# First projection by column parts, convolution output between MLP blocks, and a split last tile in a two-layer trunk

**Profiler page.** One profiled execution on the slowest core, in us unless ns is written; L12 is line 12 of the kernel. 1 busy time (PEld: TensorE's weight loads), 2 busy tenths in 40 slices (PEclk: granted clock), 3 DMA queues, 4 the chain that ended last, 5 costly groups with the idle time before them and its releaser, 6 DMA issues.

```text
span 1509.5 us, 20646 instructions; the slowest of 8 cores (1496.9 to 1509.5 us)
## 1 busy us (share of the span) xinstructions
PE 1484.6 (98%) x7160; PEld 681.7 (45%) x7160; DVE 626.3 (41%) x1062; ACT 560.7 (37%) x907; POOL 268.4 (18%) x468
## 2 busy tenths in 40 slices
PE   6999999999999999999999999999999999999997
PEld 3444444444444444444444454444444444444443
DVE  1068850200876850201632798111047679111047
ACT  3345156045122265055064542730732223730720
POOL 2227311111011111011011561210200111200100
PEclk9999999999999999999999999999999999999999
DMA  8968658889159498086479665984842876850402
GB/s 182 147 134 164 151 96 142 133 144 133 38 92 146 79 152 131 24 125 106 73 153 165 122 159 100 145 133 83 138 72 49 123 122 107 138 85 1 64 28 84
DMA packets 101925, 168.38 MB, mean 112 GB/s; under 512 B 50872, under 2 KB 50872, under 8 KB 101824
## 3 DMA queue, kind: packets, MB, share of 16 engines
q0 software_dynamic: 49104, 126.11, 53.4%
q1 hardware_dynamic: 52720, 40.96, 11.2%
HBM read 254.86 MB, written 8.39 MB: 174 GB/s over the span
## 4 chain that ended last, share of the span: by engine, by line
PE 98%; DMA 1%; ACT 0%; issue 0%; DVE 0%; POOL 0%; DVEq 0%; ACTq 0%; POOLq 0%
PE ps L612 48%; PE ps L584 48%; PE ps L777 1%; DMA xres<-x 1%; PE ps L521 1%; PE ps L600 0%; ACT t L937 0%; ACT xT L526 0%; DVE scrB L552 0%; POOL wsm L457 0%; DVE xball L493 0%; DVE st L537 0%; DVE xres L956 0%; ACT H L941 0%; ACT xball L562 0%
## 5 line engine op out<-in xcount | busy, mean ns | idle before, releaser
L584 PE MATMUL ps<-xT,wsm 128*128 128x512 bf16 x2816 | 624.2, 382 | 2.7 <-ACT rs L541 2.7
L612 PE MATMUL ps<-wbig,H 128*128 128x512 bf16 x2816 | 618.1, 380 | 0.0
L584 PEld LDWEIGHTS ps<-xT,wsm 128*128 128x128 bf16 x2816 | 276.6, 98 | 337.5 <-issue 22.8
L612 PEld LDWEIGHTS ps<-wbig,H 128*128 128x128 bf16 x2816 | 274.9, 98 | 327.3 <-issue 8.9
L937 ACT ACTIVATE t<-ps 128x512 f32<-128x512 f32 x256 | 152.8, 597 | 333.6 <-PE ps L584 333.1
L457 POOL DMA_DIRECT2D wsm<-wsm x192 | 103.4, 540 | 514.2 <-PE ps L584 413.1
L951 DVE SCALAR_TENSOR_TENSOR xres<-xres,ps 128x512 f32<-128x512 f32 x64 | 44.0, 688 | 361.6 <-PE ps L612 361.6
L941 ACT ACTIVATE H<-t 128x512 bf16<-128x512 f32 x248 | 156.4, 631 | 22.4
L465 POOL DMA_DIRECT2D wbig<-wbig x120 | 65.7, 547 | 532.4 <-PE ps L584 217.7
L956 DVE TENSOR_TENSOR xres<-xres,ps 128x512 f32<-128x512 f32 x64 | 43.8, 685 | 271.2 <-PE ps L612 271.2
L612 PE MATMUL ps<-wbig,xT 128*128 128x512 bf16 x512 | 119.1, 382 | 0.0
(11 more groups left out here) (76 smaller groups left out, 556.8 us busy)
## 6 DMA issues: line engine op xcount, KB each, us to landing
wbig<-wbig POOLq DMA_DIRECT2D x120, 512.0 KB, 7.0
wsm<-wsm POOLq DMA_DIRECT2D x192, 256.0 KB, 5.7
xres<-x SPq DMA_DIRECT2D x20, 512.0 KB, 5.6
lnc<-rows SPq DMA_DIRECT2D x17, 512.0 KB, 6.6
out<-scrB SPq DMA_DIRECT2D x16, 512.0 KB, 2.7
xres<-xball POOLq DMA_DIRECT2D x8, 512.0 KB, 7.3
xres<-scrA POOLq DMA_DIRECT2D x8, 512.0 KB, 4.9
xres<-x POOLq DMA_DIRECT2D x4, 512.0 KB, 17.8
```

Of the source, the lines that this page charges most:

```text
L584: ins = e.matmul(psum[bk][:], w[kc], xT[:, kc, tb * 512:(tb + 1) * 512], start=(kc == 0), stop=(kc == 7))
L612: ins = e.matmul(psum[bk][:], src[:, kc, tt * 128:(tt + 1) * 128], wbig[slot][:, ent0 + kc, :], start=(kc == 0 and opened is None), stop=( ...
```

**Starting point.**

| what | value |
|---|---|
| time before | 1502.54 us, median of 3 runs (1501.29 to 1504.94) |
| the profiled execution's own time | 1510.99 us |
| its span | 1509.5 us on the slowest core (1496.9 to 1509.5 us over the cores) |
| median span of cores 0 to 3, of cores 4 to 7 | 1499.4 us, 1508.7 us |
| granted TensorE clock of these, share of full speed | 0.998, 0.990 |
| TensorE matmul busy (PE) | 1484.6 us, 98% |
| VectorE (DVE), ScalarE (ACT), GpSimd (POOL) busy | 626.3, 560.7, 268.4 us |
| chain that ended last: PE | 98%, of it L612 48% and L584 48% |

**Task.**

```
# x: (8, 2048, 1024) float32; alpha = 4 ** 0.25
for i in range(2):
    if i == 0:                                    # mixer A: spatial gating
        h = gelu(x @ w_in + b_in)                 # 1024 -> 4096
        u, v = h[..., :2048], h[..., 2048:]
        v = layer_norm(v)                         # then mixed over blocks of 128 positions
        v = einsum('gts,bnsgc->bntgc', masked w_s, v) + b_s
        mix = (u * v) @ w_out + b_out             # 2048 -> 1024
    else:                                         # mixer B: gated convolution
        b, c, g = split(x @ w_in)                 # 1024 -> 3 * 1024
        mix = (b * causal_depthwise_conv3(c * g)) @ w_out
    x = layer_norm(alpha * x + mix)
    x = layer_norm(alpha * x + square(relu(x @ w1)) @ w2)   # 1024 -> 4096 -> 1024
```

**Patch.**

- The first phase of the first half is `f_start` instead of `f_phase`. It has 6 blocks in its first group. Three of them are computed in column parts while tokens arrive (0 to 256, 256 to 384, 384 to 512). For tokens 512 to 1023 the 6 blocks each hold an open PSUM bank and take one tile of 128 columns after the other.
- In every other `f_phase` the first group has 8 blocks in place of 7, there are 8 `wsm` buffers, and the first two blocks of tb = 1 are computed in two parts (512 to 896, then 896 to 1024), with the last transposes between.
- In layer B the output projection and layer norm of tiles 6 and 7 are recorded after the first and second block of the MLP's first phase, not ahead of it. The layer norm's constants are loaded after that phase.
- The last 512 output columns of the very last tile are computed in two halves of 256, with statistics by 256 columns, and its layer norm and its store by 512 columns.

```
-NSM = 7
+NSM = 8
+KEEP_B = 2
-G0 = 7
+G0 = 8
+G_START = 6
...
+        def end_columns(tt, slot):
+
+            for c0 in (0, 256):
+                bk = next_bank()
+
+                def mm(e, c0=c0, bk=bk):
+                    ins = None
+                    for kc in range(16):
+                        ins = e.matmul(psum[bk][:, 0:256], H[:, kc, tt * 128:(tt + 1) * 128],
+                                       wbig[slot][:, kc, c0:c0 + 256], start=(kc == 0), stop=(kc == 15))
+                    return ins
...
+                z = xres[:, tt, 512 + c0:768 + c0]
+                P.add("dve", lambda e, z=z, bk=bk: e.tensor_tensor(z, z, psum[bk][:, 0:256], op=ALU.add),
+                      reads=[("ps", bk), ("xres", tt, 1)], writes=[("xe", c0)], cost=0.4)
+
+        def end_ln(tt):
...
+            for i in range(4):
+                P.add("dve", lambda e, i=i: e.bn_stats(st[s][:, i, :], z[:, i * 256:(i + 1) * 256]), reads=[keys[i]],
+                      writes=[("st", s, i)], cost=0.35)
...
+            for q in range(2):
+                cl = slice(q * 512, (q + 1) * 512)
+                P.add("dve", lambda e, cl=cl: e.scalar_tensor_tensor(
+                    out=scrB[o][:, cl], in0=z[:, cl], scalar=rs[s][:], in1=lnc[:, 1, cl], op0=ALU.mult, op1=ALU.add),
+                    reads=zk[q] + [("rs", s), "lnc_b"], writes=[("B", o, q)], cost=0.69)
+                P.add("sp", lambda e, cl=cl: e.dma_start(out=out_ap[r0:r0 + 128, cl], in_=scrB[o][:, cl]),
+                      reads=[("B", o, q)], is_dma=True, stream=("out", 2 + q), cost=0.4, xfer=0.26)
...
-        def f_phase(blocks, evac):
+        def f_phase(blocks, evac, meanwhile=()):
             for gi, grp in enumerate(f_groups(len(blocks), G0)):
                 slots = {i: use_sm(blocks[i]) for i in grp}
                 for tb in range(2):
+                    opened = {}
+                    if gi == 0 and tb == 1:
+                        for i in grp[:2]:
+                            opened[i] = next_bank()
+                            part_F(slots[i], opened[i], 512, 896)
+                        flush_T()
                     for k, i in enumerate(grp):
-                        bk = gemm_F(slots[i], tb)
+                        if i in opened:
+                            bk = opened[i]
+                            part_F(slots[i], bk, 896, 1024)
+                        else:
+                            bk = gemm_F(slots[i], tb)
                         evac(i, tb, bk, gi == 0 and tb == 0)
-                        if gi == 0 and tb == 0 and k in (1, 2, 3, 4):
-                            flush_T(keep=max(0, len(pend_T) - 1))
-                            if todo_x:
-                                cast_x(0, todo_x.pop(0))
+                        if gi == 0 and tb == 0:
+                            if k < len(meanwhile):
+                                meanwhile[k]()
+                            elif k - len(meanwhile) < 4 and k > 0:
+                                flush_T(keep=max(0, len(pend_T) - 1))
                     if gi == 0 and tb == 0:
-                        flush_T()
+                        flush_T(keep=1)
+
+        def part_F(slot, bk, c0, c1):
+            b0 = c0 // 512 * 512
+
+            def mm(e):
+                ins = None
+                for kc in range(8):
+                    ins = e.matmul(psum[bk][:, c0 - b0:c1 - b0], wsm[slot][:, kc, :], xT[:, kc, c0:c1],
+                                   start=(kc == 0), stop=(kc == 7))
+                return ins
...
+        def f_start(blocks, evac):
+
+            groups = f_groups(len(blocks), G_START)
+            slots = {i: use_sm(blocks[i]) for i in groups[0]}
+
+            def transpose(bks=None):
+                xs, tt = pend_T.pop(0)
+                do_T(xs, tt, bks or (next_bank(), next_bank()))
+            for tt in range(3):
+                cast_x(0, tt)
+                transpose()
+            early = [next_bank(), next_bank(), next_bank()]
+            cast_x(0, 3)
+            for c0, c1 in ((0, 256), (256, 384)):
+                for i in range(2):
+                    part_F(slots[i], early[i], c0, c1)
+            transpose()
+            part_F(slots[2], early[2], 0, 384)
+            for i in groups[0]:
+                if i < 3:
+                    part_F(slots[i], early[i], 384, 512)
+                    evac(i, 0, early[i], True)
+                else:
+                    if i == 4:
+                        cast_x(0, 4)
+                        cast_x(0, 5)
+                        tb = (next_bank(), next_bank())
+                        transpose(tb)
+                    evac(i, 0, gemm_F(slots[i], 0), True)
+            cast_x(0, 6)
+            transpose(tb)
+            cast_x(0, 7)
+            fb = [(tb[1] + 1 + k) % 8 for k in range(len(groups[0]))]
...
+            for tt in range(4, NT):
+                for k, i in enumerate(groups[0]):
+                    part_F(slots[i], fb[k], tt * 128, tt * 128 + 128)
+                    if tt == NT - 1:
+                        evac(i, 1, fb[k], True)
+                    if k == 1 and pend_T and tt > 4:
+                        transpose(tb)
+                if tt == 4:
+                    transpose(tb)
...
-                        flush_T(keep=2)
+                        flush_T(keep=KEEP_B)
...
-                    for tt in range(4, NT):
+                    for tt in range(4, 6):
                         t_b(tt, "normal")
-
-                load_ln_consts(l * 2 + 1)
+                    meanwhile = [lambda: t_b(6, "normal"), lambda: t_b(7, "normal")]
+
...
-                    f_phase([SM_BASE[f"w1_{l}"] + fh * 16 + fc for fc in range(16)], evac_h)
+                    f_phase([SM_BASE[f"w1_{l}"] + fh * 16 + fc for fc in range(16)], evac_h, meanwhile)
+                    meanwhile = ()
+                    if fh == 0:
+                        load_ln_consts(l * 2 + 1)
```

More of the change, by code:

```diff
@@ L445, in build_nc @@
         pend_T = []
-        todo_x = []
         def next_bank():
@@ L511, in load_ln_consts, with do_T, tr @@
             load_row(lnc[:, 1, :], ["lnc_b"], (4 + idx) * 1024, "lncb")
+        def do_T(xs, tt, bks):
+            def tr(e):
+                ins = None
+                for c in range(8):
+                    ins = e.matmul(psum[bks[c // 4]][:, (c % 4) * 128:(c % 4 + 1) * 128],
+                                   xb[xs][:, c * 128:(c + 1) * 128], ident[:], start=True, stop=True)
+                return ins
+            P.add("pe", tr, reads=[xb_keys[xs], "ident"], writes=[("ps", bks[0]), ("ps", bks[1])], cost=0.5)
+            for q in range(2):
+                P.add("act", lambda e, q=q: e.activation(
+                    out=xT[:, 4 * q:4 * q + 4, tt * 128:(tt + 1) * 128],
+                    in_=psum[bks[q]][:].rearrange("p (c t) -> p c t", c=4), func=AF.Copy),
+                    reads=[("ps", bks[q])], writes=[("xT", tt, q)], cost=0.6)
         def flush_T(keep=0, upto=NT):
@@ L515, in flush_T @@
                 xs, tt = pend_T.pop(0)
[L516 to L529, removed]
+                do_T(xs, tt, (next_bank(), next_bank()))
         def emit_ln(h, tt, mode, on_pe):
@@ L568, in emit_ln @@
                     dma_T(xs, tt)
+        def end_columns(tt, slot):
[7 more added lines that the diff above has]
+                    return ins
+                P.add("pe", mm, reads=[("wb", slot, q) for q in range(4)] + [("H", kc, tt) for kc in range(16)],
+                      writes=[("ps", bk)], cost=8 * GEMM)
+                z = xres[:, tt, 512 + c0:768 + c0]
+                P.add("dve", lambda e, z=z, bk=bk: e.tensor_tensor(z, z, psum[bk][:, 0:256], op=ALU.add),
+                      reads=[("ps", bk), ("xres", tt, 1)], writes=[("xe", c0)], cost=0.4)
@@ new lines, in end_ln @@
+        def end_ln(tt):
+            z = xres[:, tt, :]
+            s = state["stat"] % 2
+            state["stat"] += 1
+            keys = [("xres", tt, 0), ("xres", tt, 0), ("xe", 0), ("xe", 256)]
+            for i in range(4):
+                P.add("dve", lambda e, i=i: e.bn_stats(st[s][:, i, :], z[:, i * 256:(i + 1) * 256]), reads=[keys[i]],
+                      writes=[("st", s, i)], cost=0.35)
+            P.add("dve", lambda e: e.bn_aggr(mv[s][:], st[s][:]), reads=[("st", s, q) for q in range(4)],
+                  writes=[("mv", s)], cost=0.27)
+            P.add("act", lambda e: e.activation(out=rs[s][:], in_=mv[s][:, 1:2], func=AF.Sqrt, bias=EPS),
+                  reads=[("mv", s)], writes=[("rs", s)], cost=0.2, table="sqrt")
+            P.add("dve", lambda e: e.reciprocal(rs[s][:], rs[s][:]), reads=[("rs", s)], writes=[("rs", s)], cost=0.17)
+            o = state["ost"] % 2
+            r0 = (NT + tt) * 128
+            zk = [[("xres", tt, 0)], [("xe", 0), ("xe", 256)]]
+            for q in range(2):
+                P.add("dve", lambda e, q=q: e.scalar_tensor_tensor(
+                    out=z[:, q * 512:(q + 1) * 512], in0=z[:, q * 512:(q + 1) * 512], scalar=mv[s][:, 0:1],
```

(43 more changed lines are left out.)

**Forecast.** TensorE was taken to bound the kernel nearly everywhere, busy 98% of the span. Start 3, turns 2.7 and end 0.8 less splitting 0.5 gave 6 us, from 1502.5 to 1496.5 us, range 1491 to 1501 us.

**Outcome.** The kernel needs nearly the same time, 0.3% less.

The changed kernel takes 1498.55 us (median of 11, 1496.77 at best); the kernel before, timed again beside it, 1504.48 us. The ratio is 0.997 with a 95% interval of 0.996 to 0.998, so 4.5 us of 1502.54 (0.003 times it). The forecast was 1496.5 us, or 0.996, a gain of 6 us.

What follows compares the result with a forecast made beforehand.

Steps and rivals of the forecast that it cites:

- within 0.3%: Whole kernel: outcome class of a time within 0.3% of before, chance 0.20, beside faster 0.75 and slower 0.05.
- start: First phase, where TensorE waits for data: computing on partial input, before four tiles are there, gains 3 us.
- turns: From convolution to MLP, once per sequence half: two full blocks cover TensorE's 1.37 us idle behind layer norms, 2.7 us gained.
- end: Last add and statistics on 256 columns, last output step half of 1.28 us, but more instructions: 0.8 us gained.
- splitting: Splitting two blocks in each of nine other phases costs some 0.5 us.
- early parts of two blocks: First phase: blocks 0 and 1 over 384 columns, 2.6 us of work moved ahead of 19.1 us.
- Narrow matmuls: First phase: eight 128-column matmuls take 0.45 and not 0.43 us, so narrow ones give back about 0.5 us.
- the strongest way to a slower kernel: Weight requests and evacuations collide, blocks 3 to 5 arrive late, turns open new waits: near 1506 us; slower had chance 0.05.

**Why the prediction was right, and where its reasons were not.**

**The size.** The forecast was a gain of 6 us, to 1496.5; measured was 0.997 of 1502.5, a gain of 4.5 us (5.3 between the medians), on the edge of what the forecast called "within 0.3%". Term by term the sum was close: start 3 and measured 2.7, turns 2.7 and 3.0, end 0.8 and 0.8, splitting 0.5 and 0.3. It was right for a core without long new waits: core 2 before took 1496.9 us, core 4 after 1491.5, a gain of 5.4. The time goes by the slowest core, and that one has waits that no term of the sum held. That the time still came within 2 us of the forecast (1498.55 against 1496.5) is in part luck, for the term of the turns had a wrong reason.

**Main cause of the outcome.** The gain is made of three parts. The first projection starts on partial input, which brings the next stage forward by 2.7 us (77.4 to 74.7 us). The two waits at the turns to the second MLP fall away: each turn takes 76.36 instead of 77.85 us, 3.0 us for both. The tail after the last matmul shrinks by 0.8 (7.8 to 7.0). Against it stand 0.3 for splitting two blocks in the seven phases outside the turns (0.04 each: the pieces of the chain are 3.49 us where two whole blocks take 3.45) and, on nearly every core, 0.4 to 0.5 for a late transposed tile in the first MLP. On the slowest cores stand up to 6.9 us more, and they set the time.

**The missing term.** The forecast named only the start, the turns, the end and the splitting. It left out that a list scheduler reorders the stages in between when the start moves. GpSimd issues the accumulating transfers, which add a bias to reloaded input tiles, from the in-order queue in which its multiplies stand. In the changed kernel the one of the third tile is planned 4.6 us behind the start of its load (7.5 before), that of the seventh 5.8 us (7.4 before). Where such a load is slow (8.4 us, on a neighbouring core 4.8), GpSimd stands up to 6.8 us, and behind it wait the gating multiplies and a power that the normalization needs. Which tile it is differs: in the first profile of the changed kernel GpSimd stood 6.6 and 6.8 us for the third tile on two cores, and 5.2 us for the seventh on the slowest one. In the gating stage this costs 0 to 4.6 us on a core, about half of the cores are hit in each execution, and the slowest sets the time.

A short distance alone does not do it. The kernel before has one too, 4.6 us at the first tile, but that load landed within 4.2 us, GpSimd stood at most 3.0 us, and TensorE waited for nothing there. In the first profile of the changed kernel GpSimd stood 4.6 and 6.7 us for two loads on core 0, whose stage took 121.7 us all the same. Nor did TensorE of the kernel before wait at the second tile, whose load took 8.6 us on one core, with 9.9 us planned. In the two orders with 4.6 us at the third tile (the changed kernel in two profiles, and one with fewer parts of the change), four or five of eight cores needed 123 to 126 us for the stage. In the four with 6.7 us or more there, and in the kernel before, no core did (121.5 to 121.8 us at full clock), though three of the four have 5.8 us at the seventh tile and 5 us at the second.

The direct test changed no work and only held the accumulating transfers back in the order, to 8 us or more behind their loads in that stage: the stage took 121.5 us on all eight cores, and the time was 0.9962 of before, 1494.85 against 1500.75 us. It doesn't tell the third tile from the seventh. The changed kernel ran at 0.997 in both of its measurements; the intervals (0.9947 to 0.9977, and 0.996 to 0.998) overlap, so how much the edit gains on the median is not settled (about 1 us by these ratios). The slowest core was 1493.3 to 1494.4 us with it and, on another chip, 1495.6 to 1497.7 us in the changed kernel run again. The rival was that full transfer engines would take the start's gain back in any order. It falls for the gating stage; but with the transfers held back TensorE waited 0.5 to 2.0 us for the late transposed tile in the first MLP, up from 0.4 to 0.5 on most cores, so a part of the gain went there. Why that tile is late stays open.

**What a wait costs.** Part of the loss is clock. On the slowest core of the first profile the stage from the gating to the first MLP's down-projection took 61.5 us instead of 56.7. Its waits there add up to 3.2 us, and behind the last, of 2.1 us, the granted clock was at half (1.2 GHz) for 3 to 4 us, which cost about 2 us more. On the slowest core of the second profile the same happened in the gating stage. It does not follow every such wait: other cores had one of 2.1 us there and kept the full clock.

That only GpSimd can issue such a transfer is what the Trainium skill says ("DMA: Bandwidth & Descriptors", section "SWDGE vs HWDGE vs iDMA": accumulating during a transfer needs GpSimd's path). No run here tried another engine.

**The start.** Forecast 3 us, measured 2.7 against the kernel before. (Against the changed kernel with its first phase put back it is 4.0, but 1.3 of that is a new wait of that run, for copies of the last transposed tile.) The forecast of 2.6 us moved ahead by early parts of two blocks held in size. What it did not see is that six open blocks need an eighth weight buffer. With the new first phase alone on seven buffers TensorE waited 0.5 to 3.6 us for the eighth block near 43 us, the clock fell to half behind the three longest of these waits, and the whole gained nothing that can be told from zero (0.9991, interval up to 1.0001). With eight buffers that wait was gone on every core.

**The turn.** Forecast 2.7 us, measured 3.0, but for a wrong reason. The prediction said that TensorE idles 1.37 us behind the last layer norms and that two full blocks put between cover it. It took the layer norm from the releaser in the profile's row. By the build order and by the times, that wait was for ScalarE's copies of a transposed tile, whose PSUM bank the next block takes: they end 0.14 us before it starts. With just the blocks put between, and first groups of seven, a wait of the same length was there at each turn (1.34 us), now because the next block needs the last tile's copies, and the turn took 78.13 us, not 76.36. An eighth weight buffer alone did not change that. What covers the copies in the changed kernel are, by the timeline, the blocks that start the second half of tokens without its last tile: 3.7 us of work over the 1.1 us of copies. That holds only where they stand behind the last transposes. In the run with the first phase put back they stood ahead of them in that phase, and TensorE waited 1.33 us on all cores. The eight-block groups and the parts were not tried apart. So the term that the forecast booked as a cost, 0.5 us for splitting, costs 0.3 and has a share in earning the 3.0.

**Narrow matmuls.** The forecast took 0.45 us for eight of 128 columns, from the transposes. The parts confirm it: 112 took 6.25 us in the chain of core 3, 55.8 ns each, and 216 of 512 columns before took 46.62 us, 215.8 each (chains of waits, after and before):

```profile
33.48 6.25 PE ps L718 x112
```

```profile
31.67 46.62 PE ps L584 x216
```

The Trainium skill ("TensorE: Matmul & The Clock Gate", section "Back-to-back issue gap") gives about 81 and 131 ns for a sustained stream with weight loads, and about 56 and 216 for an isolated matmul. Both streams here follow the latter, and the measurement decides. By the page's 81 ns, as an estimate, the 192 narrow matmuls would have cost some 5 us more, and the start would have lost time.

**The end.** Forecast 0.8, measured 0.8: from the last matmul to the end of the span 7.0 us instead of 7.8.

**The other side.** The forecast saw the strongest way to a slower kernel in late weight blocks and waits at the turns. The late blocks came true only without the eighth buffer, the waits at the turns only without the larger groups and the parts. The new waits came elsewhere: in the gating stage, which the diff does not touch, and in the first MLP's first up-projection.

**What to carry to other kernels.**

Where a scheduler orders the program, a local change moves loads and their consumers everywhere: compare the distance from each load to the in-order instruction that waits for it, also in stages that the diff leaves alone, and look at every core's trace, since one slow load on one core sets the time. Keeping more outputs open holds more input buffers, so count them together. And when a late input is the wait, give the engine work that does not need it; moving other work beside it helps only if enough of it stands behind the last dependence. Check the releaser that a profile names against the semaphore that the program waits for, when two events lie within a fraction of a microsecond.

**What the runs showed of the hardware.**

The same load of 512 KB, issued at 127.5 and 128.3 us, landed in 4.8 us on one core and in 8.4 us on another of the same execution. Which cores were slow changed from one execution to the next: 1491.8 and 1495.9 us for cores 0 and 1 in one, 1496.1 and 1491.5 in the next.

The granted clock of TensorE fell to half for 3 to 4 us behind waits of 2.3, 2.4 and 3.6 us for a weight block, and stayed full behind waits of 0.5 to 1.9 us for one. Behind waits of 2.1 us it fell on some cores and not on others. On the core with 3.6 us the matmuls that followed took 1.9 us longer than at full clock.
